# A value matmul that takes 128 stationary columns instead of 64

## What was changed

In a job of one head, the value matmul reads 128 columns of the value tile as its stationary operand: those of this head and of the other head of its pair, in their order. It writes all 128 partitions of its PSUM slot. This head's result stands on the same 64 partitions as before; the other 64 hold this head's probabilities times the neighbour's values, which nobody reads. Jobs of four heads (A and M) are as they were. The copy out of PSUM is unchanged.

```diff
                         hp = jobs[j]["v_heads"][i]
-                        part = 64 * (hp[0] % 2)
+                        if len(jobs[j]["heads"]) > 1:
+                            part = 64 * (hp[0] % 2)
+                            rows, feats = slice(part, part + 64), slice(64 * hp[1], 64 * hp[1] + 64)
+                        else:
+                            rows, feats = slice(0, P), slice(P * (hp[1] // 2), P * (hp[1] // 2) + P)
                         for m, b in enumerate(mine):
                             _, kt, _, kn = sg[b]
-                            last = pe.matmul(ps[part:part + 64, 6 + p % 2, (i // 2) * P:(i // 2) * P + r],
-                                             v_of(kt)[0:kn, 64 * hp[1]:64 * hp[1] + 64], pt[0:kn, p % 2, b, 0:r],
+                            last = pe.matmul(ps[rows, 6 + p % 2, (i // 2) * P:(i // 2) * P + r],
+                                             v_of(kt)[0:kn, feats], pt[0:kn, p % 2, b, 0:r],
                                              start=(m == 0), stop=(m == len(mine) - 1))
```

## What the kernel has to compute

```python
def _chunk_causal_prompt(q, k, v, scale):
    ...
        qi, i = args
        qchunk = (i * QBLOCK + jnp.arange(QBLOCK)) // CHUNK
        mask = (kchunk[None, :] <= qchunk[:, None])[None]
        return _attend(qi, k, v, mask, scale)
...
    # B: two softmax maps per head, 4 heads of 64 values
    ob = _full_attend(bq[:, :, :, None], bk, jnp.repeat(bv, 2, axis=2), B_SUB ** -0.5, q_start, prompt)
    ob = _rms(ob[..., 0, :] - lam * ob[..., 1, :], w["b_subln_g"]) * (1.0 - lam_init)
...
    # C: 4 heads, 96-wide keys, 64 values
    oc = _full_attend(cq[:, :, :, None], ck, kv[..., C_NOPE:], C_QK ** -0.5, q_start, prompt)
```

## Baseline

| | us |
|---|---|
| median of 3 runs | 3410.72 |
| lowest, highest | 3407.08, 3412.3 |
| span of the profiled execution | 3406.1 |
| PE busy / PEld busy in it | 2985.7 / 2776.2 |
| DVE busy / ACT busy in it | 1793.5 / 1407.6 |

### Its profile

One profiled execution on the slowest core, in us unless ns is written; L12 is line 12 of the kernel. 1 busy time (PEld: TensorE's weight loads), 2 busy tenths in 40 slices (PEclk: granted clock), 3 DMA queues, 4 the chain that ended last, 5 costly groups with the idle time before them and its releaser, 6 DMA issues. The chain is left out here.

```text
span 3406.1 us, 50141 instructions
## 1 busy us (share of the span) xinstructions
PE 2985.7 (88%) x19244; PEld 2776.2 (82%) x19244; DVE 1793.5 (53%) x2837; ACT 1407.6 (41%) x2909; POOL 163.9 (5%) x238
## 2 busy tenths in 40 slices
PE   5787788797899999999967877797888999999997
PEld 3785577486799999999957856675687999999997
DVE  5366664664545444444564586456456444454444
ACT  5556644653242233222245575546423223222332
POOL 0100002100000000000002000120000000000000
PEclk8898889897899999999988998897998999999998
DMA  4110102004011111111031101110221111111111
GB/s 174 38 42 18 33 7 56 5 12 153 25 50 44 50 45 44 44 44 50 19 119 45 45 10 31 32 34 6 68 92 44 50 44 44 44 44 50 45 44 59
DMA packets 185839, 162.22 MB, mean 48 GB/s; under 512 B 17272, under 2 KB 172408, under 8 KB 185080
## 3 DMA queue, kind: packets, MB, share of 16 engines
q1 hardware_dynamic: 185592, 158.82, 14.9%
HBM read 129.92 MB, written 29.06 MB: 47 GB/s over the span
## 5 line engine op out<-in xcount | busy, mean ns | idle before, releaser
L1500 PE MATMUL ps<-h_hi,w_hi 128*128 128x352 f32 x2496 | 545.8, 327 | 50.3 <-DVE h_lo L317 22.6
L1500 PE MATMUL ps<-h_lo,w_hi 128*128 128x352 f32 x2496 | 541.6, 325 | 0.0
L1500 PE MATMUL ps<-h_hi,w_lo 128*128 128x352 f32 x2496 | 541.4, 324 | 0.0
L1500 PEld LDWEIGHTS ps<-h_hi,w_hi 128*128 128x128 f32 x2496 | 428.1, 190 | 57.6 <-issue 43.2
L1500 PEld LDWEIGHTS ps<-h_hi,w_lo 128*128 128x128 f32 x2496 | 431.6, 189 | 0.0
L1500 PEld LDWEIGHTS ps<-h_lo,w_hi 128*128 128x128 f32 x2496 | 428.3, 190 | 0.0
L697 PE MATMUL ps<-w_hi,h_hi 128*128 128x256 f32 (+1 forms) x1152 | 337.7, 293 | 68.8 <-DVE w_lo L853 64.0
L2004 DVE TENSOR_TENSOR x_t<-ps,x_t 128x1056 f32<-128x1056 f32 x176 | 221.0, 1255 | 289.5 <-PE ps L1500 288.8
L1980 DVE SCALAR_TENSOR_TENSOR cv<-up,cols,cv 128x1058 f32<-128x1058 f32 x88 | 116.1, 1319 | 477.7 <-ACT cv L1919 477.7
L698 PE MATMUL ps<-w_lo,h_hi 128*128 128x256 f32 (+1 forms) x1152 | 332.7, 289 | 0.0
L699 PE MATMUL ps<-w_hi,h_lo 128*128 128x256 f32 (+1 forms) x1152 | 330.4, 287 | 0.0
(11 more groups left out here) (174 smaller groups left out, 4555.7 us busy)
## 6 DMA issues: line engine op xcount, KB each, us to landing
stage<-in_f_win SPq DMA_DIRECT2D x88, 512.0 KB, 3.8
stage<-in_f_wout SPq DMA_DIRECT2D x44, 512.0 KB, 3.6
stage<-in_w_in SPq DMA_DIRECT2D x64, 256.0 KB, 4.0
x_spill<-x_t SPq DMA_DIRECT2D x2, 4224.0 KB, 13.7
o_in<-o_spill SPq DMA_DIRECT2D x8, 1056.0 KB, 9.4
x_t<-x_spill SPq DMA_DIRECT2D x2, 4224.0 KB
stage<-in_w_o SPq DMA_DIRECT2D x16, 512.0 KB, 5.2
x_in<-in_x_prompt SPq DMA_DIRECT2D x1, 4096.0 KB, 13.4
```

What stands on the lines that cost most here:

```text
L1500: last = pe.matmul(ps[:, s0 + b, 0:BAND], lh, rh_[:, b * BAND:(b + 1) * BAND], start=(first_k and n == 0), stop=(last_k and n == 2))
```

## On the chip

New time over old: 0.9954, so close to no change.

| | kernel before | with the change |
|---|---|---|
| median, us | 3411.43 (3407.08 to 3412.3, 4 runs) | 3393.59 (3389.78 to 3396.74, 4 runs) |
| ratio, 95% interval | | 0.9954 (0.9940 to 0.9968) |
| profiled execution's span, us | 3406.1 | 3391.5 |
| B, layers 1 and 2, us | 132.6, 132.7 | 134.8, 136.2 |
| C, layers 1 and 2, us | 100.1, 103.0 | 91.1, 91.2 |

The kernel is faster by 0.46%, 16 to 18 us. The stages are measured in the two traces from the first score matmul of the block to the end of its last value matmul. C gives 9.0 + 11.8 = 20.8 us, B takes back 2.2 + 3.4 = 5.6 us, and everything else takes another 0.6 us; that makes the 14.6 us between the two spans. Of the 11.8 us, 2.9 come from one trace alone: in the kernel before, C of layer 2 took 103.0 us, and with C left narrow and only B changed it took 100.1 in both layers.

The account below looks back on a forecast made before the run. The prediction took TensorE as the limit only in C's long jobs: 48 groups times 0.17 us is 8 us, nothing in B, so 3410.7 less 8 gives 3403 us, with a range of 3391 to 3416.

Parts of the forecast that it names:

- 48 of C's groups: Of C's 72 value groups, some 48 lie where TensorE is the limit; 48 times 0.17 us gives 8 us.
- twice the columns cost nothing by themselves: Value matmuls of B and C: 128 stationary columns cost no more than 64, as transposes take 289 ns against 288.
- the change from 128 columns to 64 and back costs: Around B and C value groups: width change stops loads running ahead, 0.17 us idle each; equal widths let them.
- semaphore waits do not: Rival: gaps come from semaphore waits ahead of the value groups, so nothing changes; within 0.2% had chance 0.42.
- 24.5 us of such idle: Idle with nothing to wait for before B and C value loads, read as 0.17 us for each of 144 groups.
- I count one gap of the two: At C's value groups, idle partly hides behind running matmuls, so one 0.17 us gap per group counts.
- the clock appeared only as a danger: C's stretch at 0.50 might grow 20 us, giving about 3421 us; slower by over 0.2% had chance 0.12.
- In B I count nothing: B's value groups: no gain counted, as VectorE is busy 105.75 of 123 us and TensorE 91.61.

## Review

### Why the time fell, and why by twice what was predicted

The change made the kernel 0.46% faster (3393.6 us against 3411.4), for two reasons, both in C, whose limit is TensorE. Value matmuls of 64 stationary columns stood between matmuls of 128, and entering and leaving the narrow form cost TensorE 0.3 us in each long job (4.03 to 3.73 us). And with narrow products in C's first jobs TensorE stayed at 1.2 GHz some 10 us longer at the start of the stage. Against that stand dearer sample jobs and a slower B.

By stage, in each layer, from runs that changed one part of it (C narrow takes 100.1 us, B narrow 132.6):

| part of the change | us |
|---|---|
| C, first two query tiles (100.1 to 93.9) | -6.2 |
| C, other prompt tiles (93.9 to 87.9) | -6.0 |
| C, sample jobs (87.9 to 91.1) | +3.2 |
| B, prompt jobs (132.6 to 133.95 with three stretches at half clock, else unchanged) | 0 in layer 1, +1.3 in layer 2 |
| B, sample jobs (first value matmul to the end, 9.3 to 11.5) | +2.2 |

That is 6.8 us in layer 1 and 5.5 in layer 2, 12.3 in both. The profiled run of the kernel before was 2.9 us slower in C of layer 2 than this; with them it agrees with the spans. The 95% interval of the ratio, 0.9940 to 0.9968, is 11 to 20 us.

The forecast was 8 us, from 48 of C's groups. C's prompt tiles behind the first two have 24 groups in a layer, 48 in both, and they gave 12.0 us. What the prediction left out nearly cancels: C's first two query tiles gave 12.4 us, and against them stand 6.4 for C's sample jobs, 4.4 for B's and 1.3 for B's prompt jobs, 12.1 in all. That the forecast came as near as it did is in this part luck.

**That twice the columns cost nothing by themselves** was right for 128 moving columns: the matmul went from 288 ns to 287. It was wrong for 32 moving columns, which the prediction did not look at. Ten matmuls of a sample job take 1.26 us instead of 0.81. In C four such groups are 1.8 of the 3.2 us; for most of the rest, the last 3.1 to 3.3 us of C ran at half clock with the sample jobs wide, and none of its end did with them narrow. With the sample jobs kept narrow the kernel took 3384.4 us, ratio 0.9929 instead of 0.9954.

The Trainium skill, page "TensorE: Matmul & The Clock Gate", section "LDWEIGHTS (loading the stationary operand)", has the load grow with the number of stationary columns and not with the rows; an estimate by it is 107 ns for 128 columns. The trace agrees: within a sample group the matmuls start 112 ns apart with wide loads and 58 ns apart with narrow ones, while with 128 moving columns they start 112 and 109 ns apart.

**That the change from 128 columns to 64 and back costs, and that semaphore waits do not,** was right. The prediction read it from loads that waited 0.17 us for nothing and from 24.5 us of such idle; after the change 2.2 us are left. It took the 24.5 us for 144 times 0.17, one for each value group of B and C. The trace has 124 of them, 97 of 0.17 to 0.18 us at full clock and 27 of 0.22 to 0.33 at half, all in the 128 groups of the prompt. The 16 sample groups have none above 0.06 us, so there the wide form had little to win. With the first and last matmul of each group wide and the middle narrow, the joins lay where no wait stands, and C's job of 896 keys went back from 3.73 us to 4.04. With three narrow products among the wide ones of a group, that group took 1.0 us more, 0.34 each, and the kernel 3426.8 us against 3406.5. Shown is that the 64-column form is the cause. Unequal width as such is not: the sample's scores have 32 columns, and behind value matmuls of 128 columns they start after 0.03 us with no idle before their load, behind those of 64 after 0.20 us with 0.17 us of idle.

The Trainium skill, page "TensorEngine Tiling (Array Packing)", section "Tiling Modes", says "Changing tiling mode (not just tile) drains the TensorE". The trace agrees for 128 and 64 columns, with a price of about 0.1 us on the way into the narrow form (from the last transpose to the first value matmul 0.20 us instead of 0.11) and 0.17 us on the way out (0.20 instead of 0.03).

**The step that failed is the size of that term:** "I count one gap of the two", 48 groups at 0.17 us, 8 us in all. A job of 896 keys was shortened by 0.30 us and not 0.17, and the 48 groups gave 12.0 us, 0.25 each. TensorE paid at both joins, and the idle of a load is not the delay of the matmuls; that is read from the distance between their starts (4.03 us to 3.73).

**The other step that failed is that the clock appeared only as a danger.** The prediction held that full-width products might keep a stretch of C at 0.50 for longer. At the start of C it came out the other way. With nothing but C's first eight value groups of each layer made wide, the stretch at 0.50 fell from 17 us to 6.8, C from 100.1 us to 93.9, and the kernel from 3407.5 us to 3392.7. Of the 6.2 us in C, 5.6 lie ahead of the sample jobs and 0.6 in them: the narrow C ran its last 1.6 us at half clock, and this one did not. Eight pairs of joins cannot give 6.2 us: at half clock the first jobs of C shrink from 1.77 us to 1.28, so at most 8 times 0.49, 3.9 us. At least 2.3 us in a layer are the clock's, and about 3.7 if the joins are taken at 0.31. How much of it is which in each job was not separated. Why the clock returns sooner is not shown either, only that it goes with the width of these products: 6.8 us in twelve cases of twelve, 17 or more in four of four.

**"In B I count nothing"** was right as to the gain and missed a loss. B is paced by VectorE and ScalarE: in layer 1 VectorE begins its scaling of the jobs of 1,024 keys every 5.36 to 5.37 us before and every 5.37 to 5.38 after. The larger part of the loss is the sample jobs, whose stretch to the end of B grew from 9.3 to 11.5 us in both layers. The rest, 1.2 us in layer 2, goes with the clock. The time saved on TensorE becomes idle time, and in layer 2 the clock then fell within B. The kernel before, around the same place of B in layer 2:

```profile
2040.00:2050.00 10.00, 7.42 (x50) 5.70 (x49) 8.57 (x19) 8.19 (x14) 0.00 (x0) 1.00 0.03 7
```

In the kernel after:

```profile
2035.00:2045.00 10.00, 7.97 (x49) 7.06 (x47) 8.48 (x17) 8.09 (x14) 0.00 (x0) 0.83 0.03 7
```

A mean of 0.83 over 10 us is a stretch of 3.4 us at 1.2 GHz. In the 20 us before the first of these stretches TensorE's longest idle is 1.83 us, at the same place of the kernel before 1.47. Two or three such stretches stand in late B wherever B is wide throughout its prompt jobs (five of six cases), none in the ten cases where B is narrow or mixed. The prompt jobs end 1.2 to 1.3 us later with three of them, 0.7 with two, and at the same time as before in the one case without (layer 1 of the whole change). What makes the clock fall there is not shown beyond that. With B alone wide, the timeline has this value group at half clock and the next one at full; the idle on the first line is the wait for the exponentials:

```profile
359.57 0.95 PE L1089 MATMUL ps<-k_st,q_st 128*128 128x512 f32 x2 [1.81 <-ACT prob L1251]
...
361.80 2.40 PE L1125 MATMUL ps<-pt,v_big 128*128 128x128 f32 x14
...
365.78 1.73 PE L1125 MATMUL ps<-pt,v_big 128*128 128x128 f32 x14
```

That kernel took 3412.0 us against 3406.5 for the kernel before. With C alone wide it took 3385.4, ratio 0.9938.

### What to carry to other kernels

Where TensorE is the limit, look at the shapes of neighbouring matmuls. A short group of 64 stationary columns among those of 128 pays at its entry and its exit, here 0.24 to 0.31 us for a group of three to eight key tiles, while scores of 32 columns paid nothing next to 128. Columns that nobody reads are free as long as the moving side is long enough to cover the load (128 columns here, not 32). Ask of each stage on its own whether TensorE ends last: the same edit gave 21 us in C and cost 5.5 in B. And read the granted clock at the start and the end of every stage, since a few microseconds of TensorE's work there can move a stretch at half clock that is longer than they are.

### What the runs showed of the hardware

Value matmuls of 64 columns that write the two halves of the partitions in turn run partly at the same time. In group M, where the four heads of a job alternate between the halves, 16 of them take 1.07 us to the next start, the price of the joins included (kernel before):

```profile
140.47 1.15 PE L1121 MATMUL ps<-pt,v_am 128*64 128x128 f32 x16
141.54 1.22 PE L1089 MATMUL ps<-k_st,q_st 128*128 128x256 f32 x8
```

In C the 16 of a job of 1,024 keys all write one half and take 1.89 us to the next start. A narrow group is thus dear in this kernel for two reasons, and widening it removes one; giving both heads of a pair to one group, each in its half, was not tried.

A busy share near 100% did not tell half clock from full at the start of C: 10.00 us of 10 in both kernels, with 34 matmuls in one and 63 in the other.
